# A decoder trunk on 8 cores: the attention prologue is dissolved into the attention pipeline, and 17 instead of 28 experts are cast ahead

## The edit

- The prologue and its barrier are gone. Layer 0's modulation is computed as layer 1's was: each 256-column chunk as the stationary operand against one column of c, straight into feature-major form. The first 20 chunks each have a place of their own (in `hT`, in `A1` and `A0`, in the rows of `x` that are not loaded yet), and all are issued at the start, 8 of them ahead of the attention weights.
- The attention loop begins once 8 chunks and `Wqkv` have arrived. Tiles are transposed and modulated by `pro` four turns ahead. The remaining chunks of layer 0 and the 24 of layer 1 are consumed in the loop, two a turn.
- In a turn, rotation (`rope`), transposes of k (`X2k`) and of q (`X2q`) and of the output (`Y2a`) are separate steps; `Y2a` and `X2k` are issued between the groups of scores of `Y1`. They draw banks from the pool of three instead of the fixed 3 and 6.
- The gate is folded into `Wo` in the first turns, and the output bias enters as one more product.
- 17 experts instead of 28 are cast ahead: one a turn and two more. The other 15 are loaded as f32 and cast on their way in during the expert loop.

```diff
-        CAST = [[ex for ex in range(32) if ex % 8 != 7], [ex for ex in range(32) if ex % 4 != 3]]
+        CAST = [[ex for ex in range(4, 32) if ex % 5 in (0, 2, 4)], [ex for ex in range(32) if ex % 4 != 3]]
...
+        def ada_consume(l, j, nb, buf, bbuf, bias, bbias, then):
+            bk = next_bank()
+            for m in range(2):
+                for k in range(8):
+                    S.op("pe", (lambda m=m, k=k: lambda e: e.matmul(
+                        banks[bk][:, m:m + 1], buf[:, k, m * 128:(m + 1) * 128], cact_rep[:, k, 0:1],
+                        start=(k == 0), stop=(k == 7)))(),
+                         reads=[Bcact, bbuf], writes=[PB[bk]])
...
+            if j in (0, 3):
+                i = 2 * l + j // 3
+                haff_combine(i, i - 1 if i else None, adfm[:, (j + 1) * 8:(j + 2) * 8],
+                             adfm[:, j * 8:(j + 1) * 8], [Badfm[j + 1], Badfm[j]])
...
-                make_haff(0, 0, 0, 1, None)
-                compute_mod(0, 2, gtbm, Bgtbm, True)
...
-                finalize_seq(0, lambda t: next(job_b, None))
...
-            S.barrier()
...
+            for n in range(8):
+                early_issue(n)
+            for h in range(2):
+                dma("pool", "dw", Wqkv[:, 4 * h:4 * h + 4, :],
+                    wqkv_d[h * 512:(h + 1) * 512, :].rearrange("(k p) n -> p k n", p=128), writes=[BWqkv[h]])
...
+                def pro_copy(t):
+                    if t < NT:
+                        src, bsrc = (xh, Bqk32) if t < 0 else (x[:, t, :], BX[t])
+                        S.op("act", lambda e: e.activation(out=xb, in_=src, func=AF.Copy), reads=[bsrc], writes=[Bxb])
...
                     scores(0)
                     for g in range(4):
                         if g + 1 < 4:
                             scores(g + 1)
                         pv(g)
...
+                        if g == 1:
+                            norm(0)
+                        between(g)
+                    norm(1)
+                    norm(2)
...
-                for t in range(NT + 7):
...
+                for t in range(NT + 4):
+                    def between(g):
+                        if g == 0:
+                            if t >= 1:
+                                Y2a(t - 1)
+                            elif t == 0:
+                                fold(0); fold(1)
+                        if g == 1 and job1 is not None:
+                            next(job1, None)
+                        if g == 2 and t + 1 < NT:
+                            X2k(t + 1)
                     if t + 1 < NT:
                         X1(t + 1)
+                    if 0 <= t - 2 < NT:
+                        finalize_b(t - 2, None, 1, hdst=hTr[t % 2], bhdst=Bxnb[t % 2], parked=True, on_act=8)
+                    if t + 1 < NT:
+                        rope(t + 1)
+                    if job1 is not None:
                         next(job1, None)
+                    if t >= 1:
+                        moe_conv(0)
+                    if t in (5, 10):
                         moe_conv(0)
...
+                    if t < NT:
+                        Y1(t, between)
+                        pro_copy(t + 4); pro(t + 4)
...
                     if 0 <= t - 1 < NT:
                         Y2b(t - 1)
...
+                    if t + 1 < NT:
+                        X2q(t + 1)
```

More of the change, by code:

```diff
@@ L291, in build @@
         adfm = sb("adfm", [128, 48]); adabT = sb("adabT", [128, 48])
-        Badfm, BadabT, Bmod = [Buf(f"adfm{j}") for j in range(6)], Buf("adabT"), [Buf("mod0"), Buf("mod1")]
+        Badfm, BadabT, Bmod = [Buf(f"adfm{j}") for j in range(6)], Buf("adabT"), [Buf(f"mod{i}") for i in range(4)]
         Bnmr_ = [Buf(f"nmr{i}") for i in range(2)]
@@ L390, in build @@
              reads=[Bctmp], writes=[Bcact])
[L391 to L425, removed]
@@ L442, in make_haff, with haff_combine @@
[L442 to L453, removed]
+        def haff_combine(idx, ln_idx, sc, sh, bsrc):
+            rd = bsrc
@@ L672, in finalize_b @@
                 S.op("pe", (lambda k=k: lambda e: e.matmul(
[L673 removed]
+                    banks[bks[k // 4]][:, (k % 4) * 128:(k % 4 + 1) * 128], sv[:, k * 128:(k + 1) * 128], ident[:],
                     start=True, stop=True))(),
[L675 removed]
+                     reads=[bsv, Bident], writes=[PB[bks[k // 4]]])
             hd = hT[:, t, :, :] if hdst is None else hdst
@@ new lines, in ada_issue @@
+        def ada_issue(l, j, nb, buf, bbuf):
+            dma("pool", "dw", buf.rearrange("p k n -> p (k n)"), adaP_d[l, j, nb], writes=[bbuf])
+        def ada_consume(l, j, nb, buf, bbuf, bias, bbias, then):
[6 more added lines that the diff above has]
+                         reads=[Bcact, bbuf], writes=[PB[bk]])
+            c = j * 8 + nb * 2
+            S.op("dve", lambda e: e.scalar_tensor_tensor(
+                out=adfm[:, c:c + 2], in0=banks[bk][:, 0:2], scalar=(0.0 if j in (0, 3) else 1.0),
+                in1=bias[:, c:c + 2], op0=ALU.add, op1=ALU.add), reads=[PB[bk], bbias], writes=[Badfm[j]])
+            if nb < 3:
+                return
+            if j in (0, 3):
+                i = 2 * l + j // 3
+                haff_combine(i, i - 1 if i else None, adfm[:, (j + 1) * 8:(j + 2) * 8],
+                             adfm[:, j * 8:(j + 1) * 8], [Badfm[j + 1], Badfm[j]])
+            if j in (2, 5):
+                r = 2 * (1 - l) + j // 3
+                S.op("sp", lambda e: e.dma_start(
+                    out=mod_d[r].rearrange("(k p) -> p k", p=128), in_=adfm[:, j * 8:(j + 1) * 8],
+                    allow_slow_non_contiguous=True),
+                     reads=[Badfm[j]], writes=[Bmod[r]], proc="dc")
+            if then is not None:
+                then()
@@ L781, in mods1, with mods_rest @@
+        def mods_rest(bias0, bbias0):
+            chunks = [(l, j, nb) for l, j in ((0, 5), (1, 1), (1, 0), (1, 4), (1, 3), (1, 2), (1, 5)) for nb in range(4)]
+            def issue(n):
+                l, j, nb = chunks[n]
+                ada_issue(l, j, nb, stg1[n % 2], Bstg1[n % 2])
             issue(0); issue(1)
@@ L783, in mods1 @@
             for n in range(len(chunks)):
-                consume(n)
+                l, j, nb = chunks[n]
+                b, bb = (bias0, bbias0) if l == 0 else (adabT, BadabT)
+                ada_consume(l, j, nb, stg1[n % 2], Bstg1[n % 2], b, bb, None)
                 if n + 2 < len(chunks):
@@ new lines, in build @@
+            adab0 = sb("adab0", [128, 48]); Badab0 = Buf("adab0")
+            rm = sb("rm", [128, 8]); Brm = Buf("rm")
+            sel2 = sb("sel2", [128, 128], BF16); Bsel2 = Buf("sel2")
+            qk32 = sb("qk32", [128, 20, 64]); Bqk32 = Buf("qk32")
+            rot = sb("rot", [128, 20, 64], BF16); Brot = Buf("rot")
+            rot2 = rot[:].rearrange("p h d -> p (h d)")
+            tA = sb("tA", [128, 20, 32]); tB = sb("tB", [128, 20, 32])
+            BtA, BtB = Buf("tA"), Buf("tB")
@@ new lines, in build @@
+            kpad = sb("kpad", [128, 4, 2, 128], BF16); Bkpad = Buf("kpad")
+            Vaug = [sb(f"Vaug{i}", [128, 4, 65], BF16) for i in range(3)]
+            BV = [Buf(f"V{i}") for i in range(3)]
+            dent = sb("dent", [128, 16]); Bdent = Buf("dent")
+            gtb16 = gtbm[:].bitcast(BF16)
+            qT = gtb16[:, 0:1024].rearrange("p (k c) -> p k c", k=8); BqT = Buf("qT")
+            ao2 = gtb16[:, 1024:2048]; Bao = Buf("ao")
+            ao = ao2.rearrange("p (h d) -> p h d", d=64)
@@ new lines, in build @@
+            gtf16 = gtbf[:].bitcast(BF16)
+            xb, Bxb = gtf16[:, 0:1024], Buf("xb")
+            borow, Bborow = gtf16[:, 1024:2048], Buf("borow")
+            kT = [W[:, 20480 + i * 1024:20480 + (i + 1) * 1024].rearrange("p (v c) -> p v c", v=8) for i in range(2)]
+            BkT = [Buf(f"kT{i}") for i in range(2)]
+            PT = [W[:, 22528 + i * 1024:22528 + (i + 1) * 1024].rearrange("p (b c) -> p b c", b=2) for i in range(2)]
+            BPT = [Buf(f"PT{i}") for i in range(2)]
@@ new lines, in build @@
+            BWqkv, BWo_ = [Buf("Wqkv0"), Buf("Wqkv1")], [Buf(f"Wo{i}") for i in range(4)]
+            ang = R[:, 544:1088].rearrange("p (t f) -> p t f", t=17)
+            ki = R[:, 1088:1632].bitcast(I32).rearrange("p (t f) -> p t f", t=17)
+            kf = R[:, 0:544].rearrange("p (t f) -> p t f", t=17)
+            posi = R[:, 1632:1649].bitcast(I32); posf = R[:, 1664:1681]; invf = R[:, 1696:1728]
+            Bpos, Binvf, Bang, Bkf, Bki = Buf("pos"), Buf("invf"), Buf("ang"), Buf("kf"), Buf("ki")
@@ new lines, in build @@
+            xh = qk32[:].rearrange("p h d -> p (h d)")[:, 0:1024]
+            gtrow, Bgtrow = A1[:], BA1
+            ch_h = [hTf[:, n * 2048:(n + 1) * 2048].rearrange("p (k n) -> p k n", k=8) for n in range(8)]
+            ch_x = [x[:, 6 + n, :].bitcast(BF16).rearrange("p (k n) -> p k n", k=8) for n in range(10)]
+            Bch_h, Bch_x = [Buf(f"chh{n}") for n in range(8)], [Buf(f"chx{n}") for n in range(10)]
```

(163 more changed lines are left out.)

257 lines of the change are left out of this document (54 added, 203 removed).

## The computation

```python
c_act = jax.nn.silu(c)
for i in range(DEPTH):                                   # DEPTH = 2, x is (2, 8192, 1024)
    mod = (c_act @ ada_w[i] + ada_b[i])[:, None, :]      # ada_w[i] is 1024 x 6144
    sh_m, sc_m, gt_m, sh_f, sc_f, gt_f = jnp.split(mod, N_MOD, axis=-1)
    h = x * (1 + sc_m) + sh_m
    if i % N_MIXERS == 0:
        y = sliding_window_sink_attention(h, cos, sin, attn_w_qkv[j], ...)
    else:
        y = chunked_spatial_gating(h, gmlp_w_in[j], ...)
    x = layer_norm(DEEPNORM_ALPHA * x + (1 + gt_m) * y, post_ln_g[i, 0], post_ln_b[i, 0])
    h = x * (1 + sc_f) + sh_f
    y = hierarchical_moe(h, ...)                         # 32 experts, 1024 -> 2 x 256 -> 1024
    x = layer_norm(DEEPNORM_ALPHA * x + (1 + gt_f) * y, post_ln_g[i, 1], post_ln_b[i, 1])
```

## The kernel as it stood

| what | before |
|---|---|
| time, median of 3 runs | 2590.55 us (2588.99 to 2601.97) |
| the profiled execution's own time | 2600.16 us |
| its span on the slowest core (core 3) | 2598.8 us |
| spans of the 8 cores | 2530.6 to 2598.8 us |
| mean granted TensorE clock, die 0 and die 1 | 0.776 and 0.778 |
| busy: PE, DVE, ACT, POOL | 52%, 50%, 24%, 17% of the span |
| chain that ended last, by engine | DMA 36%, PE 25%, DVE 20%, issue 11% |
| DMA packets, mean rate | 433.08 MB, 167 GB/s |

### One profiled run, no edit

The page is one execution under the profiler, slowest core; times in us unless marked ns, Lnnn a source line. Parts: engine busy times, 40 slices in busy tenths (PEclk is TensorE's granted clock), DMA queues, the critical chain, the costliest instruction groups (busy, mean ns, idle before and its releaser), DMA issues.

```text
span 2598.8 us, 30329 instructions; the slowest of 8 cores (2530.6 to 2598.8 us)
## 1 busy us (share of the span) xinstructions
PE 1360.6 (52%) x9403; PEld 823.3 (32%) x9403; DVE 1290.6 (50%) x2493; ACT 623.4 (24%) x1195; POOL 444.6 (17%) x564
## 2 busy tenths in 40 slices
PE   1245772662653355544622787888953455556400
PEld 0132431341332234323511343444421343334300
DVE  0364442543444355435522866767644345555478
ACT  0142431331332111111201344444422221112100
POOL 1110000200201311111110221222301311111152
PEclk9997886786876677767866899998976687778755
DMA  8993796996998599979997388887865599999762
GB/s 187 159 131 50 110 125 88 126 105 88 112 95 153 114 238 255 251 212 245 255 226 144 65 154 154 146 147 146 131 104 179 126 231 247 245 253 258 271 234 105
DMA packets 113288, 433.08 MB, mean 167 GB/s; under 512 B 19093, under 2 KB 43797, under 8 KB 100757
## 3 DMA queue, kind: packets, MB, share of 16 engines
q0 software_dynamic: 61936, 211.43, 55.7%
q1 hardware_dynamic: 51178, 219.54, 25.3%
HBM read 474.44 MB, written 182.54 MB: 253 GB/s over the span
## 4 chain that ended last, share of the span: by engine, by line
DMA 36%; PE 25%; DVE 20%; issue 11%; ACT 4%; POOL 2%; SPq 1%; DVEq 1%; ACTq 0%; another core or an unknown queue 0%; POOLq 0%
DMA sb_W<-wb 8%; DMA sb_x<-xd 6%; DMA sb_R<-ada_w 5%; PE bank L1274 4%; DMA sb_fmb<-post_ln_bT 4%; DMA ys<-sb_hT 3%; PE bank L1584 3%; DMA sb_W<-ys,sb_idx 3%; PE bank L914 2%; PE bank L1064 2%; PE bank L1510 2%; PE bank L1541 2%; DVE sb_x L1340 2%; DVE sb_hT L1299 1%; PE bank L1004 1%
## 5 line engine op out<-in xcount | busy, mean ns | idle before, releaser
L1274 PE MATMUL bank<-sb_hT,sb_W 128*128 128x256 bf16 x1984 | 303.2, 319 | 149.2 <-DMA sb_W<-wb 125.3
L1274 PEld LDWEIGHTS bank<-sb_hT,sb_W 128*128 128x128 bf16 x1984 | 220.1, 114 | 202.8 <-issue 152.4
L1256 ACT ACTIVATE sb_hT<-bank,sb_H 128x256 bf16<-128x256 f32 x256 | 130.4, 562 | 417.0 <-PE bank L1247 417.0
L1261 DVE TENSOR_SCALAR sb_hT<-bank,sb_H 128x256 bf16<-128x256 f32 x256 | 126.8, 537 | 201.1 <-PE bank L1247 143.7
L635 POOL TENSOR_TENSOR sb_rstdt<-sb_mvt,sb_eps_t 128x1 f32<-128x1 f32 x64 | 29.0, 453 | 870.3 <-DVE sb_mvt L631 690.7
L1299 DVE TENSOR_TENSOR sb_hT<-bank,sb_gtbf 128x512 f32<-128x512 f32 x176 | 121.5, 691 | 59.3 <-DMA ys<-sb_hT 42.3
L1584 PE MATMUL bank<-sb_W,sb_Z 128*128 128x512 bf16 x512 | 139.8, 423 | 6.4 <-issue 6.4
L1295 PE MATMUL bank<-sb_W,sb_R 128*128 128x512 bf16 x496 | 131.9, 413 | 18.1 <-DVE sb_hT L1299 11.1
L1510 PE MATMUL bank<-sb_x,sb_Z 128*128 128x512 bf16 x512 | 126.7, 392 | 8.6 <-DVE sb_cact_rep L1565 5.7
L1541 PE MATMUL bank<-sb_x,sb_Z 128*128 128x512 bf16 x512 | 120.9, 379 | 0.0
L1247 PE MATMUL bank<-sb_ident,sb_hT 128*128 128x128 bf16 x512 | 48.2, 238 | 132.2 <-DMA sb_hT<-xh,sb_slots 72.1
(11 more groups left out here) (247 smaller groups left out, 2790.2 us busy)
## 6 DMA issues: line engine op xcount, KB each, us to landing
wb<-moe_w POOLq DMA_DIRECT2D x52, 1536.0 KB, 24.0
sb_W<-wb SPq DMA_DIRECT2D x50, 1536.0 KB, 33.5
ys<-sb_hT SPq DMA_DIRECT2D x44, 1024.0 KB, 22.9
ys<-sb_Z SPq DMA_DIRECT2D x20, 1024.0 KB, 29.0
sb_W<-moe_w POOLq DMA_DIRECT2D x12, 1536.0 KB, 17.2
sb_R<-ada_w POOLq DMA_DIRECT2D x24, 512.0 KB, 8.3
sb_A<-adaP POOLq DMA_DIRECT2D x24, 512.0 KB, 9.2
sb_x<-xin SPq DMA_DIRECT2D x16, 512.0 KB
```

What stands on the lines that cost most here:

```text
L1256: S.op("act", (lambda k=k, src=src: lambda e: e.activation(out=hTe[i][:, k, :], in_=src, func=AF.Identity, scale=H1[haff][:, k:k + 1], bia ...
L1261: S.op("dve", (lambda k=k, src=src: lambda e: e.tensor_scalar(out=hTe[i][:, k, :], in0=src, scalar1=H1[haff][:, k:k + 1], scalar2=H0[haff] ...
L1274: S.op("pe", (lambda k=k, f=f, fc=fc: lambda e: e.matmul(banks[bk][:, f * 256:(f + 1) * 256], wgu[:, k, fc:fc + 128], hTe[i][:, k, :], sta ...
```

## Expected

The prediction took the prologue as bound by chunk transfers two in flight, the attention loop by no engine, the expert loop by transfers. 2590 - 228 (108, 80 and 40 saved) + 55 gave about 2420 us, 8 in 10 between 2345 and 2495.

## Timing with the edit

New time over old: 0.9362, so faster.

The changed kernel takes 2433.19 us (median of 4 runs, 2425.42 to 2445.72) against 2596.26 us of the kernel before in the same comparison: a ratio of 0.9362, 95% interval 0.9315 to 0.9409, some 163 us less. The profiled execution took 2433.36 us with a span of 2432.3 us, the spans of the 8 cores 2382.4 to 2432.3 us, and the mean clocks of the dies are 0.775 and 0.777 against 0.776 and 0.778 before.

What follows compares the result with a forecast made beforehand.

Steps and rivals of the forecast that it cites:

- The start: Prologue: first projection begins near 100 us instead of 208.90, 108 us earlier; 70 us of transfers plus 30 us.
- The tiny loads: Attention loop: VectorE's 95 us behind two tiny loads may cost half as much with half the casts, 40 us saved.
- The turn: Attention loop, 16 turns: 26 us each instead of 30 to 33, with scores for TensorE during the rotation; about 80 us saved.
- The expert loop: Expert loop, bound by transfers: 11 more experts loaded as f32 cost 5 us each, about 55 us given back.

## Afterwards

### Why the prediction was right: two gains as forecast in sum, with other reasons inside them

The forecast was 2420 us, with 2345 to 2495 as its range; 2433 us were measured. The main cause of the gain is that the attention loop starts earlier and is no longer paced by casting transfers, the conversions of experts from f32 to bf16 in HBM that run beside it. Up to the first output projection the change saves 97 us (274 to 177 us), in the 15 turns that follow 113 us (533 to 420), and it gives back 12 us between the loops and 33 us in the expert loop. Of the 113 us, 74 came in the old kernel by fewer casts alone.

**The start: close in size, by two errors that offset each other.** The forecast took the first projection from 209 to about 100 us, 108 us earlier. It called the prologue bound by its chunks' transfers, two in flight at a time, and added up 10.5 MB at the prologue's 150 GB/s, 70 us, and 30 us for the first issues and the first tile. The first projection in fact starts at 65 us, 144 us earlier. With the first 8 chunks held to two in flight it starts at 67 us, with a ratio of 0.936 as with all in flight, so the number in flight is not what counts. The amount stands as the reason: 8 chunks, the projection weights and a few tiles of x instead of a whole prologue. At the 177 GB/s of the start the 10.5 MB are some 60 us, an estimate, which leaves little of the 30 us added. What the forecast did not have is that 47 us of this are lost again before the first output projection (65 us from first projection to first output projection before, 112 us after). The gate of the attention must go to HBM and come back as a row to be folded into the weights, and the load of that row is issued at about 130 us, when the 4 KB store ahead of it has landed. With TensorE's visible wait of 21.30 us taken away, the store was issued 24 us earlier, among the weight transfers; it then took 44 us to land instead of 16, and nothing was gained. That 97 us came out near 108 is luck.

**The tiny loads: the term was too small and its reading too wide.** The forecast took the 49.78 and 45.24 us of two 4 KB loads as VectorE's stalls, 95 us, and let them shrink to half, 40 us saved, because there are fewer casts. These are times from issue to landing; VectorE stood idle 78.5 us of them. With 17 casts put alone into the kernel before, and nothing else of the change, 13 turns fall from 484 to 410 us; the loads land in 1.8 us, and the stalls are gone whole. In the changed kernel the casts matter even more: with 28 casts its 13 turns take 520 us instead of 380, and TensorE stood 89.8 us for weight chunks, which landed in 36.3 us in the median against 13.1 us with 17, and 50.4 us behind VectorE's stalls. The changed kernel takes two such chunks a turn where the old one took three in two turns; whether that or their place among the casts makes them late was not tried. The two parts of the change need each other. The new pipeline with 28 casts takes 0.9771 of the time before, the old one with 17 casts 0.9817, both together 0.9362; the savings of 2.3% and 1.8% add to 4.1%, and 6.4% were measured.

The Trainium skill (Trainium Kernel Development and Optimization, section Key Constraints) says that transfers issued from the SyncE, ScalarE and GpSimd queues run on the same 16 engines and interleave. The trace agrees that the queues share them: loads on SyncE's queue landed in 1.8 or in 52.1 us, by the number of casts on GpSimd's.

**The turn: the step that failed.** The forecast gave a turn 26 us instead of 30 to 33, 80 us in all, because scores stand between the transposes and keep TensorE at work. (Its own sum, 660 us less 95 over 16 turns, gives 35 us and not 30 to 33.) The turn after is 29.2 us (380 us over 13). The old loop freed of its casts takes 31.5 us (410 over 13), so the new order is worth about 2.3 us a turn, some 30 us, and in it the transposes and modulation of a tile, which the prologue did before, are done as well. The spread has no part in it that could be measured: with the transposes put back in two blocks the kernel takes a ratio of 0.9343 against 0.9362, within either's interval. TensorE meets one wait wherever the transposes stand, 88.1 us in 13 turns of the old loop with 17 casts, behind VectorE's eviction of a chunk, 62.5 us in the new one and 51.6 us without the spread, both behind ScalarE. Nor do transfers hold it still: with 8 casts the DMA share falls from 0.84 to 0.52 and the 13 turns stay at 380 us. What part of the rest of the reordering gives the 30 us was not tried. The two errors, a turn too short and stalls too cheap, offset each other: 120 us forecast, 113 us measured, of which 74 by the casts, 30 by the order in 13 turns and 9 in the last two. That the sum came out is luck again.

**The expert loop: right direction, price too high.** 11 more experts as f32 were to cost 55 us, 5 us each. The loop takes 33 us more, 3 us each; in the old pipeline the same 11 cost 36 us. With 9 more again the whole kernel rises from 0.9362 to 0.9485 of the time before, some 32 us or 3.5 us each. Why it is 3 and not 5 was not tried. Of the three numbers tried 17 casts are the best: 11 more cost the loop 140 us and save 27, 9 fewer save the loop nothing and cost about 30.

**Not in the sum: 12 us between the loops.** Most of it comes with the set of experts that is cast: 17 casts instead of 28 take this stretch from 60 to 69 us in the old kernel and from 64 to 72 in the new one. The first four experts are then f32 loads, started at the end of the attention loop, and SyncE was held 36.17 us in the issue of a store beside them; whether that hold is the reason was not tried.

### What to carry to other kernels

Before a loop is reordered, ask which transfers run beside it for a later stage: removing some of that work can be worth more than the reordering, and the reordering may need it to pay. A DMA share of 0.84 and one of 0.91 look alike, yet one loop was free of its transfers and the other paced by them; change the amount of background traffic in both directions and see whether the turn follows. When a wait is taken away and nothing moves, look for the transfer that lands at the same time in both traces, and ask in each what held it: here it was other transfers in one and the store itself in the other. And when a chain shows a transfer's duration, look up how long an engine stood idle for it: 95 us of landings were 78.5 us of stall.

### What the runs showed of the hardware

- A 4 KB load on SyncE's queue landed in 1.8 us (old kernel) and 5.0 us (new) with one casting transfer a turn on GpSimd's queue, and in 49.8 and 52.1 us with two.
- A 4 KB store in some 1,000 packets of 4 bytes landed 16 us after its issue with the transfer engines nearly idle (share 0.01), and 44 us after it among weight transfers (share 1.05); the weights' transfers lasted until about 130 us beside it, 115 us without.
- Issuing a transfer can hold the issuing engine: SyncE spent 36.17 us in the issue of one 256 KB store.
- The DMA share does not tell the rate: 108 GB/s at a share of 0.91 in the attention loop with 28 casts, 219 GB/s at 0.95 in the expert loop of the changed kernel.
- TensorE's granted clock was 0.75 in the 13 turns with 28 casts, where TensorE was busy 289 of 528 us, and 0.85 with 17, where it was busy 274 of 380 us, for nearly the same products.
